# Branch products of a hybrid trunk by Strassen's scheme, with evictions shared by ScalarE and VectorE

**Profile.** The page is one execution under the profiler, slowest core; times in us unless marked ns, Lnnn a source line. Parts: engine busy times, 40 slices in busy tenths (PEclk is TensorE's granted clock), DMA queues, the critical chain, the costliest instruction groups (busy, mean ns, idle before and its releaser), DMA issues.

```text
span 3052.9 us, 49631 instructions
## 1 busy us (share of the span) xinstructions
PE 2976.9 (98%) x21706; PEld 1615.5 (53%) x21706; DVE 1260.3 (41%) x2404; ACT 628.3 (21%) x1421; POOL 444.3 (15%) x558
## 2 busy tenths in 40 slices
PE   7999999999998999999999999999999989999998
PEld 3554667766545444444455546677565454444443
DVE  4459743365344121221254696443744332122123
ACT  3141002244323000000032410112534230000001
POOL 0011007621001000000100100265210010000000
PEclk9999999999999999999999999999999989999999
DMA  6245422432334999999941553334224359999996
GB/s 267 111 156 192 158 104 96 160 132 75 141 152 159 407 395 400 404 395 396 377 175 56 191 183 136 128 100 162 100 75 162 128 210 404 401 404 395 397 401 262
DMA packets 99928, 698.17 MB, mean 229 GB/s; under 512 B 11466, under 2 KB 22774, under 8 KB 64384
## 3 DMA queue, kind: packets, MB, share of 16 engines
q1 hardware_dynamic: 72928, 616.59, 51.3%
q0 software_dynamic: 20736, 62.80, 6.9%
q10 hardware_dynamic: 6048, 15.62, 1.4%
HBM read 619.97 MB, written 74.99 MB: 228 GB/s over the span
## 4 chain that ended last, share of the span: by engine, by line
PE 94%; ACT 2%; DMA 2%; DVE 1%; issue 1%; ACTq 0%; DVEq 0%; POOLq 0%
PE unit L1696 14%; PE unit L1099 12%; PE work L1699 11%; PE unit L1179 7%; PE work L1696 7%; PE unit L1145 7%; PE unit L1157 5%; PE unit L1198 4%; PE unit L1554 4%; PE unit L1089 3%; PE unit L1136 2%; PE work L1343 1%; PE work L1113 1%; PE work L1366 1%; PE unit L1195 1%; DMA ring<-in_w_ada 1%
## 5 line engine op out<-in xcount | busy, mean ns | idle before, releaser
L2743 DVE SCALAR_TENSOR_TENSOR arena<-work,arena 32x256 f32<-32x256 f32 x128 | 61.7, 482 | 536.5 <-PE work L1699 535.1
L1696 PE MATMUL unit<-ring,arena 128*32 128x512 f32 x2112 | 244.4, 604 | 3.4 <-DVE arena L2731 3.4
L1145 PE MATMUL unit<-hT,ring 128*128 128x512 f32 x512 | 225.3, 593 | 0.0
L1099 PE MATMUL unit<-hT,ring 128*128 128x512 f32 x512 | 222.2, 592 | 0.0
L2213 ACT ACTIVATE arena<-work 128x512 f32<-128x512 f32 x32 | 19.1, 597 | 822.4 <-PE work L1714 822.4
L1699 PE MATMUL work<-ring,arena 128*32 128x256 f32 x3072 | 183.8, 380 | 2.4 <-DVE arena L2731 2.4
L1052 POOL DMA_INDIRECT moe_sum<-arena,slotu x30 | 43.2, 1440 | 942.8 <-DVE arena L2748 942.8
L1099 PE MATMUL unit<-arena,ring 128*128 128x512 f32 x384 | 167.9, 593 | 1.6 <-ACT arena L1802 0.9
L1099 PEld LDWEIGHTS unit<-hT,ring 128*128 128x128 f32 x512 | 96.2, 190 | 115.8 <-issue 115.5
L1145 PEld LDWEIGHTS unit<-hT,ring 128*128 128x128 f32 x512 | 95.0, 190 | 109.3 <-issue 109.3
L1696 PEld LDWEIGHTS unit<-ring,arena 128*32 128x32 f32 x2112 | 70.1, 112 | 149.5 <-issue 143.8
(11 more groups left out here) (465 smaller groups left out, 4667.5 us busy)
## 6 DMA issues: line engine op xcount, KB each, us to landing
ring<-in_w_e_up SPq DMA_DIRECT2D x64, 2048.0 KB, 17.8
ring<-in_w_in SPq DMA_DIRECT2D x32, 2048.0 KB, 10.1
arena<-in_w_e_gate SPq DMA_DIRECT2D x32, 2048.0 KB, 16.2
arena<-in_w_e_down SPq DMA_DIRECT2D x32, 2048.0 KB, 19.1
xT<-in_w_e_gate SPq DMA_DIRECT2D x30, 2048.0 KB, 16.2
ring<-in_w_e_down SPq DMA_DIRECT2D x30, 2048.0 KB, 16.8
ring<-in_w_ada SPq DMA_DIRECT2D x24, 2048.0 KB, 9.5
arena<-spill SPq DMA_DIRECT2D x18, 1280.0 KB, 7.1
```

The source lines that it names most:

```text
L1099: last = mm(bank[:, :], w[:, k, m * P:(m + 1) * P], src[:, k, 0:TS], start=k == 0, stop=k == kk - 1)
L1145: last = mm(bank[:, :], w[:, k, m * P:(m + 1) * P], hT[:, k, 0:TS], start=k == 0, stop=k == KD - 1)
L1696: last = mm(big[SLOTP * c:SLOTP * c + SLOTP, :], x[:, s0:s0 + SLOTP], w[:, kk, 512 * (c // 2):512 * (c // 2) + 512], start=k == 0, stop=k ...
L2743: STT(y[SLS:SLS + SLOTP, 256 * c:256 * c + 256], W[5][r, 0:256], gpro[r, e:e + 1], gatep[r, :], ALU.mult, ALU.mult)
```

**Old kernel.**

- time, median of 3 runs: 3051.25 us (3048.46 to 3051.97)
- the profiled execution's span: 3052.9 us
- PE busy: 2976.9 us (98%)
- DVE busy: 1260.3 us (41%)
- ACT busy: 628.3 us (21%)
- POOL busy: 444.3 us (15%)
- the chain that ended last: PE 94%, ACT 2%, DMA 2%, DVE 1%

**Computes.**

```python
merged = (jax.nn.sigmoid(ga) * (oa @ lw['w_br_a'])      # oa, ob, oc: 640 x 512
          + jax.nn.sigmoid(gb) * (ob @ lw['w_br_b'])    # w_br_*: 512 x 1024
          + jax.nn.sigmoid(gc) * (oc @ lw['w_br_c']))
x = x + gt1 * (merged @ lw['w_out'])                    # w_out: 1024 x 1024
```

**Modification.** Each half of a branch product becomes two groups of seven products of 2 x 128 by 2 x 320 blocks (Strassen's scheme in Winograd's form), each with a PSUM unit of its own. GpSimd forms the sums of activation blocks (t1 to t4) and of weight blocks (s1 to s4). Some products accumulate on what is in their bank. ScalarE copies products 0, 2, 3 and 6 of a group, VectorE adds products 1, 4 and 5 to these copies straight from PSUM, then merges the group for both output tiles. The four `scale_sub` steps follow the merges of four groups. The output product stays plain, but VectorE now adds it to x straight from PSUM, without ScalarE's scaled copy. Half of x is loaded back later than before.

```diff
-UNITS_OF = dict(ada=0, fm=5, tm=5, br=5, late=0, fast=14)
+UNITS_OF = dict(ada=0, fm=5, tm=5, br=14, late=0, fast=14, wo=5)
...
-SUB_AT = [(0, 1, 2), (1, 0, 0), (1, 0, 2), (1, 1, 0)]
+SUB_AT = [(0, 1, 0), (0, 1, 1), (1, 0, 0), (1, 0, 1)]
... GpSimd
+                    sum_up("bt3", b, t3, b22, b12, ALU.subtract)
+                    sum_up("bt1", b, t1, b12, b11, ALU.subtract)
+                    sum_up("bt2", b, t2, t3, b11, ALU.add, "bt3")
+                    sum_up("bt4", b, t4, b21, t2, ALU.subtract, "bt2")
...
+                    sum_up("bs1", i, s1, a21, a22, ALU.add)
+                    sum_up("bs3", i, s3, a11, a21, ALU.subtract)
+                    sum_up("bs2", i, s2, s1, a11, ALU.subtract, "bs1")
+                    sum_up("bs4", i, s4, a12, s2, ALU.subtract, "bs2")
... TensorE
+                def part(n, r, x, y, m):
+                    bank = begin(n)
+                    kk, cols = x.shape[1], y.shape[2]
+                    for k in range(kk):
+                        last = mm(bank[:, 0:cols], x[:, k, tile_t(m)], y[:, k, :], start=r in (0, 1, 3) and k == 0,
+                                  stop=k == kk - 1, skip_group_check=r not in (0, 1, 3))
+                    used(last)
+                    return ((a11, b11, 0, 0), (a12, b21, 0, 0), (s2, t2, "s2", "t2"), (s1, t1, "s1", "t1"),
+                            (s3, t3, "s3", "t3"), (s4, b22, "s4", 0), (a22, t4, 0, "t4"))
...
+                        for g in range(2):
+                            for r, (x, y, w, t) in enumerate(parts):
+                                if w:
+                                    pe.wait_ge(sig["summed"], task_done(l, "b" + w, 2 * b + half))
+                                if t:
+                                    pe.wait_ge(sig["summed"], task_done(l, "b" + t, b))
+                                part(br_part(l, s, half, g, r), r, x, y, g)
... ScalarE
+                            for r, dst in ((0, c[:, 0, 0:TH]), (2, c[:, 0, TH:T]), (3, c[:, 1, TH:T]), (6, c[:, 1, 0:TH])):
+                                n = br_part(l, s, half, q, r)
+                                if r == 0 and i >= 2:
+                                    act.wait_ge(sig["merged_ready"], i - 1)
+                                act.wait_ge(sig["unit_emptied"], n)
+                                emptied(a_(dst, unit(n)[:, 0:TH], ACT.Copy))
+                                for g_, m in GATE_AT.get((g, q, r), ()):
...
+                                    a_(gsig[g_][:, m, :], gsig[g_][:, m, :], ACT.Sigmoid).then_inc(sig["gate_ready"], 1)
...
-                    emptied(a_(xtmp[:, u % 2, :], unit(wo_unit(l, u // 4, u % 4))[:, :], ACT.Copy,
-                               scale=mod[:, 16 + u, 0:1]))
... VectorE
+                            for r, x in ((1, c[:, 0, 0:TH]), (4, c[:, 1, TH:T]), (5, c[:, 0, TH:T])):
+                                dve.wait_ge(sig["unit_computed"], n + r + 1)
+                                dve.wait_ge(sig["unit_emptied"], n + r)
+                                TT(x, x, ps[(n + r) % 2][:, 0:TH], ALU.add).then_inc(sig["unit_emptied"], 1)
...
                             if b == 0:
-                                TT(dst, gate, prod, ALU.mult).then_inc(sig["merged_ready"], 1)
+                                TT(dst, gate, c, ALU.mult).then_inc(sig["merged_ready"], 1)
                             else:
-                                ch.link(TT(prod, gate, prod, ALU.mult))
-                                TT(dst, dst, prod, ALU.add).then_inc(sig["merged_ready"], 1)
+                                ch.link(TT(c, gate, c, ALU.mult))
+                                TT(dst, dst, c, ALU.add).then_inc(sig["merged_ready"], 1)
+                            if (b, half, g) in SUB_AT:
+                                scale_sub(SUB_AT.index((b, half, g)))
...
-                    TT(x, x, xtmp[:, u % 2, :], ALU.add).then_inc(sig["x_added"], 1)
+                    STT(x, ps[n % 2][:, :], mod[:, 16 + u, 0:1], x, ALU.mult, ALU.add).then_inc(sig["unit_emptied"], 1)
```

More of the change, by code:

```diff
@@ L79, in kind_of @@
 def kind_of(name):
-    if name in ("ada", "gc", "va", "vc", "ga", "gb"):
-        return dict(ada="ada", gc="late", va="tm", vc="tm", ga="fast", gb="fast")[name]
+    if name in ("ada", "gc", "va", "vc", "ga", "gb", "wo"):
+        return dict(ada="ada", gc="late", va="tm", vc="tm", ga="fast", gb="fast", wo="wo")[name]
     return "br" if name.startswith("br") else "fm"
@@ L110 @@
 SUMS = NT + NE - 1
-XADDS = 10 + KD
-LAST_ADDS = XADDS * (DEPTH - 1) + KD
+XADDS = 2 + KD
+LAST_ADDS = XADDS * (DEPTH - 1)
 SQADDS = KD - 2
@@ L155, in wo_unit, with br_part @@
     return unit_no(l, "wo") + (8 + half if m is None else 4 * half + m)
+def br_part(l, s, half, g, r):
+    return unit_no(l, "br" + s, half, 7 * g + r)
 def chunk_no(l, name, i=0):
@@ L331 @@
 TASKS = {_gap: fast_tasks(_u) for _gap, _u in DRAINS.items()}
-TASK_AT = {_t: _n for _n, _t in enumerate(_t for _gap in list(GAPS) + ["rest"] for _t in TASKS[_gap])}
+BR_ORDER = [("w", 0, 0), ("t", 0, 0), ("w", 0, 1), ("t", 1, 0), ("w", 1, 0), ("w", 1, 1), ("w", 2, 0), ("t", 2, 0), ("w", 2, 1)]
+BR_TASKS = [_t for _kind, _b, _h in BR_ORDER for _t in
+            ([(_k, _b) for _k in ("bt3", "bt1", "bt2", "bt4")] if _kind == "t" else
+             [(_k, 2 * _b + _h) for _k in ("bs1", "bs3", "bs2", "bs4")])]
+TASK_AT = {_t: _n for _n, _t in enumerate([_t for _gap in list(GAPS) + ["rest"] for _t in TASKS[_gap]] + BR_TASKS)}
 def task_done(l, *task):
@@ L376 @@
 NPV = 1 + H
-SUB_AT = [(0, 1, 2), (1, 0, 0), (1, 0, 2), (1, 1, 0)]
+GATE_AT = {(_g, _q, _r): [(_g, _m)] for _g in (0, 2, 3, 4, 5) for _q, _r, _m in ((0, 0, 0), (0, 3, 2), (1, 0, 1), (1, 3, 3))}
+GATE_AT |= {(0, 1, 6): [(1, _m) for _m in (0, 2, 1, 3)]}
+SUB_AT = [(0, 1, 0), (0, 1, 1), (1, 0, 0), (1, 0, 1)]
 class Signals(dict):
@@ L508, in build, with br_blocks @@
         gsig = [xflat[:, 0:4 * T].rearrange("p (k t) -> p k t", k=4)] + [at((17408, 12800)[i % 2], (4, T)) for i in range(5)]
-        brs, brsp = at(15360, (2, TS)), at(16384, (H, TP))
-        xtmp, xtmpp = at(0, (2, TS)), at(2 * TS, (2, H, TP))
+        csum = [at(o, (2, T)) for o in (15360, 25088)]
+        bsum = [[a[:, 2 * TH * i:2 * TH * i + 2 * TH].rearrange("p (k t) -> p k t", k=2) for i in range(4)]
+                for a in (xflat[:, H * T:2 * H * T], at(19968, (4 * T,)), xflat[:, H * T:2 * H * T])]
+        def br_blocks(words):
+            w = words[:, 0:2048].rearrange("p (k n) -> p k n", k=H)
+            made = [words[:, 2048 + 512 * i:2560 + 512 * i].rearrange("p (k n) -> p k n", k=2) for i in range(4)]
+            return [w[:, 2 * j:2 * j + 2, 256 * i:256 * i + 256] for i in range(2) for j in range(2)] + made
+        xtmpp = at(2 * TS, (2, H, TP))
         sqp = at(13056, (KD, TP))
@@ L772, in _ @@
                     load_plan(last + 4 + g)
-                    sp.wait_ge(sig["merged_ready"], 5 * (6 * l + g - 1))
+                    sp.wait_ge(sig["merged_ready"], 2 * (6 * l + g - 1))
                     if g == 2:
@@ L777, in _ @@
                     if g == 2:
-                        sp.dma_start(xflat, xspill[l]).then_inc(sig["x_moved"], 16)
+                        sp.dma_start(xflat[:, 0:H * T], xspill[l][:, 0:H * T]).then_inc(sig["x_moved"], 16)
                 for q in range(last + 10, PRE_CHUNKS):
                     load_plan(q)
+                sp.wait_ge(sig["unit_computed"], unit_no(l, "wo"))
+                sp.dma_start(xflat[:, H * T:], xspill[l][:, H * T:]).then_inc(sig["x_returned"], 16)
                 for q, (e, part) in enumerate(MOE):
@@ L829, in load_sums @@
                         .then_inc(sig[f"sums{m % NBUF}_loaded"], 16)
-                pool.wait_ge(sig["sums_turned"], l + 1)
+                pool.wait_ge(sig["decays_ready"], 5 * l + 3)
                 pool.dma_start(gscr[l].rearrange("(r c) -> r c", c=P), gcT).then_inc(sig["scratch_moved"], 16)
@@ L1011, in _, with sum_up, br_sums, br_weights @@
                         load_bias(h + 2)
+                def sum_up(kind, i, out, x, y, op, behind=None):
+                    if behind:
+                        pool.wait_ge(sig["summed"], task_done(l, behind, i))
+                    pool.tensor_tensor(out, x, y, op).then_inc(sig["summed"], 1)
+                def br_sums(b):
+                    src = dict(a=oaT, b=obT, c=ocT)[BRANCHES[b]]
+                    b11, b12 = [src[:, 0:2, TH * i:TH * i + TH] for i in range(2)]
+                    b21, b22 = [src[:, 2:4, TH * i:TH * i + TH] for i in range(2)]
+                    t1, t2, t3, t4 = bsum[b]
+                    if b == 0:
+                        pool.wait_ge(sig["delta_turned"], H * (l + 1))
+                        pool.wait_ge(sig["scores_computed"], NA * (2 * l + 2))
+                    elif b == 1:
+                        pool.wait_ge(sig["attn_out"], 2 * NPV * (l + 1))
+                        pool.wait_ge(sig["sub_summed"], l + 1)
+                    else:
```

(119 more changed lines are left out.)

**Forecast.** TensorE was taken to bound the branch stage. Products of 92 us plus 27 us of waits gave 119 us against 107 us, 12 to 13 us more per layer, 25 us in all: 3076 us, range 3058 to 3092.

**After the run.** Change in run time: +2.0%.

The changed kernel takes 3111.09 us (median of 4 runs, 3107.64 to 3117.03), the kernel before 3050.16 us beside it: a ratio of 1.0198, with a 95% interval of 1.0185 to 1.021. It is 61 us slower; 25 us were forecast, and the time lies above the range. The profiled execution (3107.64 us, the fastest of the four) has a span of 3105.7 us, against 3052.9 us before.

A forecast was written before the change was run, and what follows sets the result against it.

The forecast's parts named there:

- The time of the products: Branch stage: 336 matmul instructions of 320 columns at 0.275 us each, 92 us a layer.
- the saving: Branch stage: products take 92 us instead of 106.4 us, so 14 us saved per layer, 29 us in all.
- The waits for VectorE: Branch-stage handoffs: merges cost TensorE 5.5 us a layer; reciprocals and scalings lengthen four waits, adding 21.6 us.
- 92 + 27 = 119 us: Branch stage per layer: products plus waits for VectorE, against 107 us before, 12 to 13 us more.
- The strongest way to the other side: VectorE's backlog mostly hidden by TensorE's other waits: 29 us saved less 11 us merge stalls, 3033 us; chance of faster 0.10.
- GpSimd's sums: Branch stage: about 56 us a layer on GpSimd, running ahead and hardly waited for.
- The output product: Its direct addition takes one ScalarE pass from an engine that is not the limit; counted as nothing.

**Why the prediction was wrong: right about the waits, blind to the clock behind them.**

The main cause of the 61 us: the change puts VectorE into the eviction order of two PSUM banks, VectorE does long work ahead of those evictions, and each long wait costs TensorE its length and then a stretch at half clock. The loss lies in the branch stage: it takes 140.4 us in layer 0 and 141.0 in layer 1, 112.3 in each before, 56.9 us more in all. The two profiled executions differ by 52.8 us (3105.7 against 3052.9; the medians by 61), so the rest of the kernel is no slower. The runs take the loss apart. With the four scalings left out the changed kernel fell from 3111.09 to 3057.47 us (53.6 us); with the second merge instruction left out as well, to 3030.85 (26.6 us more); with ScalarE's four squares moved behind its first evictions, to 3025.17 (5.7 us more), 25.3 us under the kernel before. The kernel before took 3050.42 us beside the first of these and 3050.48 us beside the other two.

**The time of the products: right; the saving: somewhat too large.** 92 us a layer were forecast for the 336 matmul instructions. From the stage's first branch product to the first output product the kernel with all long waits removed takes 876.3 - 775.5 = 100.8 us in layer 0; less 7.0 us of other matmuls and 1.9 us of waits that is 91.9 us. The kernel before takes 112.3 us for the same stage; less the same other matmuls and 0.8 us of waits that is 104.5 us. The forecast took 106.4 us for it, the sum of two groups' busy times that overlap where the groups meet, and so saved 14 us a layer where 12.6 were to be had.

**The waits for VectorE: right.** Four waits of 4.6, 4.6, 6.2 and 6.2 us and five of about 1.1 us were forecast, 27 us a layer. The trace after has 5.17, 4.55, 5.95 and 5.95 us, one of 2.1 and four of 0.97 us, 27.6 us in all. They could be worked out because the order of evictions is strict: TensorE can run three products, 3.2 us, past the last one of a group, and VectorE's merge and scaling are longer. The sum came out a little better than its terms: 0.45 + 2 x 1.5 + 0.5 - 3.2 us is a short wait of 0.75 us, not 1.1, and with the long ones worked out in the same way (4.3 and 5.8 us) the layer comes to 24 us, not 27. The terms leave out the handing over between the engines, such as the 0.15 us from the end of an eviction (818.33 us) to TensorE's next matmul (818.48 us).

**The step that failed is the sum "92 + 27 = 119 us".** It added the products (92 us) and the waits for VectorE (27 us) and priced a wait at its length, with all products at full clock. The trace shows the granted clock at 1.00 through the stage before, and at 0.50 in the 4 us from 818 us on, behind a wait of 5.17 us, where eight matmul instructions take 4.60 us instead of 2.39. In the profiled execution the stage takes 140.4 us; less 7.0 us of other matmuls, 30.3 us of waits and the 91.9 us at full clock, about 11 us a layer are left to the half clock. That is most of the 16 us a layer by which the stage is longer than forecast; the wait for ScalarE (2.7 us, below) and the smaller saving are the rest. The run that shows the cause added 22 useless matmuls to each layer, in the four waits: the clock stayed at 1.00 behind them and the kernel went from 3111.09 to 3095.41 us, 15.7 us faster, out of the some 22 us of both layers. Behind two shorter waits, which were not filled, the clock still fell. The Trainium skill, in "TensorE: Matmul & The Clock Gate", section "Part 1: The HAM clock gate (the "warmup" mystery)", says that "the default state is throttled, and activity releases the throttle"; this trace agrees, with 0.50 behind the waits and 1.00 once they are filled.

**A wait that was not seen.** TensorE's third product waits 2.7 us in each layer for the eviction of the first (5.3 us in both): ScalarE still has four squares to do, 2.6 us. The kernel before hid them behind its second unit, whose matmuls take 3.6 us; the new second product takes 1.2 us. With the squares moved the wait was 0.2 us, and the kernel 5.7 us faster.

**The strongest way to the other side** was named as a backlog that hides behind other waits. It did not: TensorE had no other waits at these points. The 3033 us given for it took the scalings as hidden and the merges' waits as paid; the run without the scalings took 3057.47 us, because the merges' waits came to 10.7 us a layer and not 5.5, and in layer 0 half clock followed one of them (2.3 us) and the wait for ScalarE's squares.

**GpSimd's sums: right that they are hardly waited for; that they slow VectorE was not seen.** In the changed kernel TensorE waits for none of them at any length, but where a merge ran beside them VectorE's instruction took up to 2.44 us instead of 1.49 (below). **The output product: nothing, as forecast.** From its first matmul to the token sums behind it is 59.1 us in both (888.22 to 947.36 and 916.02 to 975.16 us). Shortly behind it, in layer 0, the profile after shows half clock in a stretch of short matmuls with TensorE always busy (0.68 and 0.50 in two stretches of 4 us), where the profile before shows 1.00; why was not tried. It leaves no cost over both layers: from the token sums to the first expert's matmuls take 36.2 and 37.7 us before, 37.8 and 36.1 us after.

That the place and the pieces of the scaling and not its amount are at fault is shown by a run that kept all of it on VectorE, in five pieces, each behind the eviction of the second product of a group: 3070.19 us, 41 us less than the change.

**What to carry to other kernels.**

Before units are made shorter, count how long TensorE can run past the last evicted unit (here two banks and a strict order give three products, 3.2 us) and set it against the longest chain that any evicting engine has ahead of an eviction; long work that was harmless behind 3.5 us units becomes a wait behind 1.1 us units. Put such work where the engine has the longest time until it is wanted again, and keep a chain of merge instructions out of the evicting engine or shorten it. And price a wait of TensorE of several microseconds at its length plus the half clock behind it: here 27.6 us of waits for VectorE and 2.7 for ScalarE drew about 11 us more in a layer. Shorter waits, of 2 to 3 us, can draw it too.

**What the runs showed of the hardware.**

The clock did not fall only behind the longest waits: in the changed kernel it fell after 2.7 us (0.72 in the 4 us from 784 us on), and in the run with the spread scaling after 2.0 us (28 instructions in 9.47 instead of 7.78 us), while in the changed kernel a wait of 2.1 us and the four of 0.97 us left it at 1.00. The length of a wait alone does not decide. Behind the same wait of 2.7 us at the stage's start, 12 instructions took 5.16 us in layer 0 and 3.69 us in layer 1 of one execution (the kernel without the scaling). What else decides was not tried.

VectorE and GpSimd slow each other. A VectorE instruction with two SBUF inputs of 1,280 elements took 1.49 us with GpSimd idle, also while the DMA engines moved 407 GB/s (858.36 us in the changed kernel), and 2.44 us with GpSimd's sums beside it; GpSimd's sums of 640 elements went from 1.54 to 2.77 us. The additions with one input in PSUM (0.47 to 0.49 us) and the reciprocal (4.15 us) did not change. The Trainium skill, in "GPSIMD Engine Reference", section "1. Specifications", lists GpSimd's SBUF interfaces as shared with VectorE, with contention for VectorE instructions with two SBUF inputs; the run without the scaling agrees, 1.49 against 2.44 us. In the timeline of the run with the spread scaling both can be seen, the merge on VectorE and the sums on GpSimd:

```profile
859.76 2.77 POOL L1036 TENSOR_TENSOR xT<-xT,arena 128x640 f32<-128x640 f32 x1
...
861.18 2.70 DVE L2726 TENSOR_TENSOR arena<-arena 128x1280 f32<-128x1280 f32 x1
```
